# An encoder layer on eight cores: undivided F32 in place of hi and lo parts

## What was changed

No chunk is divided any more: `w_hi`, `w_lo` and all hi and lo copies of other operands are gone, and all products are plain F32 from the raw buffer. Keys, scores, mixing of x and the memory products have 128 columns stationary and are one F32 matmul each. Own-row chunks have the core's 64 rows stationary twice, on the left and on the right half of the array, each with 256 of the 512 columns; the weights' columns are laid out for that by the host. The accumulator is then 128 x 256, and `stage` and `fold` handle two tiles where they handled four. cc and ch add the two border rows with 32-column products. There are 14 raw buffers from the start and up to 19 later. The stream has a new order, up and down chunks alternate by block, wo and down chunks are halves of K over all 1024 columns. Layer norms work on 128 x 512, with mean and variance joined by small matmuls. The square of relu moves from GpSimd to ScalarE, the convolution to VectorE; small tables come in fewer loads.

```diff
-RAW = 7
-HI = 4
+SLOTS = 14
...
-chunk cc0 0; stage dq1; kT 0 2; split ch0 0; split ch0 1; kT 0 3
-chunk cc0 1; scores 0; scores 1; split dk1 0; exp 0; diag 0
...
+chunk cc0 1; stage cc0; scores 0; exp 0; diag 0
+chunk ch0 0; scores 1; exp 1; diag 1; turn_p 0
...
+chunk gl0 1; stage gl0; mix_x 2
+chunk gl1 0; fold gl0
...
-                act.activation(dest, raw[SLOT[c]][:], ACT.Copy).then_inc(hi_ready, 1)
...
-                dve.tensor_tensor(lo, raw[SLOT[c]][:], hi.bitcast(F32), ALU.subtract).then_inc(lo_ready, 1)
...
-            def three_pass(dst, lhs, rhs, start, stop):
-
-                pe.matmul(dst, lhs[0], rhs[0], start=start, stop=False)
-                pe.matmul(dst, lhs[0], rhs[1], start=False, stop=False)
-                return pe.matmul(dst, lhs[1], rhs[0], start=False, stop=stop)
...
+            def column_halves(dst, stationary, moving, start, stop):
+
+                for a in range(2):
+                    mm = pe.matmul(dst[a * T:(a + 1) * T], stationary[a], moving[a], start=start, stop=stop)
+                return mm
+
+            def keys(name, half, w):
...
+                for k, f in pairs:
...
+                    mm = pe.matmul(part[f][:], w[:, cols], tile(raw[SLOT[CHUNK_NO["xT", half]]], k),
+                                   start=half == 0 and k == 0, stop=half == 1 and k == KH - 1)
+                return mm
...
+                        mm = column_halves(dst[:, 0:HB], st, [w[:, k * NB + a * HB:k * NB + (a + 1) * HB] for a in range(2)],
+                                           start, stop and not conv)
+                        if conv:
+
+                            ends = xo[:, kk, TH - 32:TH]
+                            for f in range(4):
+                                at_col = k * NB + (0, 2, 1, 3)[f] * P
+                                mm = pe.matmul(dst[32 * f:32 * f + 32, HB:HB + P], ends, w[:, at_col:at_col + P], start=False,
+                                               stop=stop)
...
                 elif kind == "mix_x":
...
-                        mm = three_pass(part[f % 4][:], lhs, (pT_hi[:, k, :], pT_lo[:, k, :]), k == 0, k == S // P - 1)
+                        xr = raw[SLOT[CHUNK_NO["xr", k // 2]]]
+                        mm = pe.matmul(part[f % 4][:], xr[:, k % 2 * D + f * P:k % 2 * D + (f + 1) * P], pT[:, k, :], start=k == 0,
+                                       stop=k == S // P - 1)
```

More of the change, by code:

```diff
@@ L37 @@
 NB = 512
+HB = NB // 2
 HEADS = 8
@@ L75 @@
[L75 to L85, removed]
@@ L155 @@
[L155 to L163, removed]
-"""
-def read_schedule(order):
-    steps = order.replace("\n    ", " ").replace("\n", ";").split(";")
+STREAM = """
+xT 0; dk0 0; xT 1; dk0 1; dq0 0; dq0 1; cc0 0; cc0 1; ch0 0; ch0 1; dk1 0; dk1 1; dq1 0; dq1 1; cc1 0; cc1 1;
@@ new lines @@
+up4 0; up4 1; down3 0; down3 1; up5 0; up5 1; down4 0; down4 1; up6 0; up6 1; down5 0; down5 1; up7 0; up7 1;
+down6 0; down6 1; down7 0; down7 1
+"""
+ORDER = """
+chunk dk0 0; bias 0; bias 1
+chunk dk0 1; lam; kT 0; kT 1; kT 2; kT 3
+chunk dq0 0
+chunk dq0 1; stage dq0
+chunk cc0 0; fold dq0; band 0
+chunk cc0 1; stage cc0; scores 0; exp 0; diag 0
+chunk ch0 0; scores 1; exp 1; diag 1; turn_p 0
+chunk ch0 1; stage ch0; scores 2; exp 2; diag 2; turn_p 1; band 1
+chunk dk1 0; conv_turn 0; scores 3; exp 3; diag 3; turn_p 2
@@ new lines @@
+chunk dk1 1; conv 0; turn_p 3; kT 4; kT 5; kT 6; kT 7
+chunk dq1 0
+chunk dq1 1; stage dq1
+chunk cc1 0; fold dq1
+chunk cc1 1; stage cc1; scores 4; exp 4; diag 4
+chunk ch1 0; scores 5; exp 5; diag 5; turn_p 4
+chunk ch1 1; stage ch1; scores 6; exp 6; diag 6; turn_p 5
+chunk cb0 0; conv_turn 1; scores 7; exp 7; diag 7; turn_p 6; conv 1
+chunk cb0 1; stage cb0; turn_p 7
+chunk cb1 0; fold cb0; mix_x 0
+chunk cb1 1; stage cb1; mix_x 1
+chunk gl0 0; fold cb1
+chunk gl0 1; stage gl0; mix_x 2
+chunk gl1 0; fold gl0
@@ new lines @@
+chunk gl1 1; stage gl1; mix_x 3
+chunk mq0 0; fold gl1
+chunk mq0 1; stage mq0; mix_x 4
+chunk mq1 0; fold mq0
+chunk mq1 1; stage mq1; mix_x 5
+chunk mk0 0; fold mq1; z_stage 0 0; mix_x 6
+chunk mk1 0; z_fold 0 0; z_stage 1 0; mix_x 7
+chunk mk0 1; z_fold 1 0; z_stage 0 1
+chunk mk1 1; z_fold 0 1; z_stage 1 1
+chunk gl2 0; z_fold 1 1; m_scores 0
+chunk gl2 1; stage gl2; m_scores 1
+chunk dv0 0; fold gl2; m_turn 0
+chunk dv1 0; m_turn 1; mix_mem 0
+chunk dv0 1; stage dv0; mix_mem 1
+chunk dv1 1; stage dv1; mix_mem 2
@@ new lines @@
+chunk gl3 0; att_turn 0; mix_mem 3
+chunk gl3 1; stage gl3; att_turn 1
+chunk out0_0 0; fold gl3
+chunk out0_0 1; stage out0_0
+chunk out0_1 0; fold out0_0; lnrow 0
+chunk out0_1 1; stage out0_1; lnrow 1
+chunk gl4 0; fold out0_1
+chunk gl4 1; stage gl4; lnrow 2
+chunk mv0 0; fold gl4; lnrow 3
+chunk mv0 1; stage mv0
+chunk mv1 0; fold mv0
+chunk mv1 1; stage mv1
+chunk gl5 0; fold mv1
+chunk gl5 1; stage gl5
+chunk out1_0 0; fold gl5
+chunk out1_0 1; stage out1_0
+chunk out1_1 0; fold out1_0
+chunk out1_1 1; stage out1_1
@@ new lines @@
+chunk out2_0 0; fold out1_1
+chunk out2_0 1; stage out2_0
+chunk out2_1 0; fold out2_0
+chunk out2_1 1; stage out2_1; ax; pairs
+chunk wo0 0; fold out2_1
+chunk wo0 1
+chunk wo1 0
+chunk wo1 1; norm1; lnstat 0; turn_x1
+chunk up0 0
+chunk up0 1; stage up0
+chunk up1 0; fold up0
+chunk up1 1; stage up1
+chunk down0 0; fold up1
+chunk down0 1
+chunk up2 0
+chunk up2 1; stage up2
+chunk down1 0; fold up2
+chunk down1 1
+chunk up3 0
+chunk up3 1; stage up3
+chunk down2 0; fold up3
+chunk down2 1
+chunk up4 0
@@ L170, in read_schedule, with read_steps @@
+chunk up4 1; stage up4
+chunk down3 0; fold up4
+chunk down3 1
+chunk up5 0
+chunk up5 1; stage up5
+chunk down4 0; fold up5
+chunk down4 1
+chunk up6 0
+chunk up6 1; stage up6
+chunk down5 0; fold up6
+chunk down5 1
+chunk up7 0
+chunk up7 1; stage up7
+chunk down6 0; fold up7
+chunk down6 1
+chunk down7 0
+chunk down7 1; norm2; lnstat 1
+"""
+def read_steps(text):
+    steps = text.replace("\n", ";").split(";")
     return [tuple(int(w) if w.isdigit() else w for w in step.split()) for step in steps if step.strip()]
+SCHEDULE = read_steps(ORDER)
@@ L173 @@
+CHUNKS = read_steps(STREAM)
+CHUNK_NO = {s: i for i, s in enumerate(CHUNKS)}
 SPECIAL = ("xT", "xr", "mT", "mr")
[L174 to L189, removed]
@@ L192 @@
-JOIN = joining_chunks()
-def raw_slots():
-    queue, slots, before = [(i, None) for i in range(RAW)], [], []
-    for c in range(len(CHUNKS)):
-        slot, last = (RAW + JOIN.index(c), None) if c in JOIN else queue.pop(0)
+LAST = len(CHUNKS) - 1
+assert CHUNKS[LAST] == ("down7", 1)
+W_CHUNKS = [s[1:] for s in SCHEDULE if s[0] == "chunk"]
+W_NO = {s: i for i, s in enumerate(W_CHUNKS)}
+assert sorted(W_CHUNKS) == sorted(s for s in CHUNKS if s[0] not in SPECIAL)
+ACC_BLOCKS = [s[0] for s in W_CHUNKS if s[1] == 0 and s[0][:2] not in ("dk", "mk") and s[0][:4] != "down" and s[0] != "wo1"]
@@ new lines @@
+ACC_NO = {b: i for i, b in enumerate(ACC_BLOCKS)}
+STAGES = [s for s in SCHEDULE if s[0] == "z_stage" or s[0] == "stage" and ("fold", s[1]) in SCHEDULE]
+STAGE_NO = {s: i for i, s in enumerate(STAGES)}
+TURN_KINDS = ("bias", "fold", "scores", "conv_turn", "turn_p", "att_turn", "z_fold", "m_scores", "m_turn", "turn_x1",
+              "lnrow", "lnstat")
+TURN_JOBS = [s for s in SCHEDULE if s[0] in TURN_KINDS]
+TURN_NO = {s: i for i, s in enumerate(TURN_JOBS)}
+PART_STEPS = [s for s in SCHEDULE if s[0] in ("mix_x", "mix_mem") or s[0] == "chunk" and s[1][:2] in ("dk", "mk")]
@@ new lines, in part_banks, with part_use, gone @@
+def part_banks(step):
+    if step[0] == "mix_x":
+        return (step[1] % 4,)
+    if step[0] == "mix_mem":
+        return (step[1],)
+    if step[1][:2] == "mk":
+        return (2 * step[2] + int(step[1][2]),)
+    return (0, 1, 2, 3) if step[2] == 0 else ()
+def part_use(step, bank):
+    return sum(bank in part_banks(s) for s in PART_STEPS[:PART_STEPS.index(step)])
+def gone(chunk):
+    special = {"xT": ("chunk", "dk1", 1), "xr": ("mix_x", 7), "mT": ("m_scores", 1), "mr": ("mix_mem", 3)}
+    return SCHEDULE.index(special.get(chunk[0], ("chunk", *chunk)))
@@ new lines @@
+OPENED_BY = [("scores", HEADS - 1)] * 4 + [("mix_x", 7)]
+CLOSED_BY = {SLOTS - 2: ("mix_mem", 0), SLOTS - 1: ("mix_x", 7)}
+def raw_slots():
+    free = [(-1, slot, None) for slot in range(SLOTS)]
+    free += [(SCHEDULE.index(step), SLOTS + i, step) for i, step in enumerate(OPENED_BY)]
+    slots, before = [], []
+    for chunk in CHUNKS:
+        free.sort()
+        at = next(i for i, f in enumerate(free) if f[1] not in CLOSED_BY or gone(chunk) < SCHEDULE.index(CLOSED_BY[f[1]]))
+        _, slot, step = free.pop(at)
@@ L200, in raw_slots @@
         slots.append(slot)
-        before.append(last)
-        queue.append((slot, c))
+        before.append(step)
+        free.append((gone(chunk), slot, SCHEDULE[gone(chunk)]))
     return slots, before
@@ L207, with build @@
 SLOT_USE = [SLOT[:c].count(s) for c, s in enumerate(SLOT)]
[L208 to L229, removed]
```

(226 more changed lines are left out.)

1241 lines of the change are left out of this document (384 added, 857 removed).

## The program it belongs to

```python
proj = x @ w_in                       # (512,1024) @ (1024,11264): conv ch, cb, cc; dq, dk, dv; mq; gates gl
out_a = (c_b * conv3(c_c * c_h)) @ w_conv_out
# differential attention, 8 heads x 2 x 64, relative bias
p = softmax(q1 k1 + bias) - lam * softmax(q2 k2 + bias)
out_b = (rms_norm(p @ v) * (1 - lam_init)) @ w_diff_out
mk, mv = split(mem @ w_mem_kv)        # 256 memory tokens, 4 heads of 256
out_c = (softmax(mq mk) @ mv) @ w_mem_out
merged = sigmoid(gl) gates times out_a, out_b, out_c, summed
x = layer_norm(ALPHA * x + merged @ w_o)
x = layer_norm(ALPHA * x + square(relu(x @ w_mlp1)) @ w_mlp2)
```

## The kernel as it stood

| | before |
|---|---|
| time, median of 3 runs | 380.08 us (379.7 to 383.67) |
| the profiled execution's span | 381.4 us |
| TensorE (PE) busy | 332.2 us, 87% |
| weight loads (PEld) busy | 252.8 us, 66% |
| VectorE (DVE) busy | 274.1 us, 72% |
| ScalarE (ACT) busy | 237.8 us, 62% |
| HBM read | 110.96 MB, 292 GB/s over the span |
| chain that ended last | PE 43%, DVE 14%, DMA 12%, ACT 8% |
| ScalarE hi parts (L584) | 81 of 128x2048, 153.3 us busy |
| VectorE lo parts (L781) | 81 of 128x2048, 184.8 us busy |

### One profiled run, no edit

The page is one execution under the profiler, slowest core; times in us unless marked ns, Lnnn a source line. Parts: engine busy times, 40 slices in busy tenths (PEclk is TensorE's granted clock), DMA queues, the critical chain, the costliest instruction groups (busy, mean ns, idle before and its releaser), DMA issues.

```text
span 381.4 us, 4244 instructions; the slowest of 8 cores (365.1 to 381.4 us)
## 1 busy us (share of the span) xinstructions
PE 332.2 (87%) x1576; PEld 252.8 (66%) x1576; DVE 274.1 (72%) x275; ACT 237.8 (62%) x273; POOL 31.4 (8%) x33
## 2 busy tenths in 40 slices
PE   3948999999989999997899999866749979999991
PEld 2826867777666888876766688735527865886850
DVE  2258698655999936557676969854898992877956
ACT  3446586545769566485779578743739963876801
POOL 2000100130050000000000000000000240241200
PEclk9998999999999999998999999996976887888886
DMA  7999899895899999969999999999999999999401
GB/s 177 250 342 343 247 317 314 282 270 155 261 322 334 332 347 351 335 250 298 300 336 335 338 346 342 268 334 333 339 342 351 336 346 348 336 330 330 150 0 28
DMA packets 18035, 111.50 MB, mean 292 GB/s; under 512 B 2616, under 2 KB 2872, under 8 KB 5280
## 3 DMA queue, kind: packets, MB, share of 16 engines
q1 hardware_dynamic: 17248, 107.82, 85.1%
q0 software_dynamic: 768, 3.43, 4.0%
HBM read 110.96 MB, written 0.28 MB: 292 GB/s over the span
## 4 chain that ended last, share of the span: by engine, by line
PE 43%; DVE 14%; DMA 12%; ACT 8%; issue 2%; SPq 0%; DVEq 0%; ACTq 0%
DMA raw<-stream 12%; PE acc L1065 8%; PE acc L1066 8%; DVE w_lo L781 6%; ACT w_hi L584 4%; PE part L1065 4%; PE part L1066 3%; PE part L1056 3%; PE part L1058 3%; PE part L1057 3%; PE part L1064 3%; PE acc L1064 2%; PE turn L1205 1%; PE turn L1207 1%; PE part L1148 1%
## 5 line engine op out<-in xcount | busy, mean ns | idle before, releaser
L781 DVE TENSOR_TENSOR w_lo<-raw,w_hi 128x2048 fp32r<-128x2048 f32 x81 | 184.8, 2307 | 54.1 <-ACT w_hi L584 53.9
L584 ACT ACTIVATE w_hi<-raw 128x2048 fp32r<-128x2048 f32 x81 | 153.3, 1911 | 35.6 <-DMA raw<-stream 16.8
L1065 PE MATMUL acc<-w_hi,x_hl 128*128 128x512 f32 x152 | 66.2, 436 | 5.9 <-DVE x_lo L891 3.1
L1066 PE MATMUL acc<-w_lo,x_hl 128*128 128x512 f32 x152 | 63.7, 419 | 0.0
L1065 PEld LDWEIGHTS acc<-w_hi,x_hl 128*128 128x128 f32 x152 | 31.6, 208 | 14.3 <-issue 4.0
L1066 PEld LDWEIGHTS acc<-w_lo,x_hl 128*128 128x128 f32 x152 | 31.6, 208 | 6.8 <-issue 0.6
L1056 PE MATMUL part<-xT_hi,w_hi 128*128 128x512 f32 x64 | 26.3, 412 | 7.0 <-DVE w_lo L786 6.6
L600 ACT ACTIVATE stage<-acc 128x512 f32<-128x512 f32 x28 | 16.5, 590 | 16.5 <-PE acc L1066 13.4
L1058 PE MATMUL part<-xT_hi,w_lo 128*128 128x512 f32 x64 | 25.9, 404 | 0.0
L1057 PE MATMUL part<-xT_lo,w_hi 128*128 128x512 f32 x64 | 25.9, 404 | 0.0
L558 POOL TENSOR_TENSOR hs<-relu 128x256 f32<-128x256 f32 x8 | 16.5, 2068 | 106.1 <-ACT relu L633 106.1
(11 more groups left out here) (206 smaller groups left out, 566.5 us busy)
## 6 DMA issues: line engine op xcount, KB each, us to landing
raw<-stream SPq DMA_DIRECT2D x99, 1024.0 KB, 14.6
raw<-stream SPq DMA_DIRECT2D x12, 256.0 KB, 7.7
band<-bias_rows POOLq DMA_DIRECT2D x4, 512.0 KB, 7.8
ln_sb<-ln_rows POOLq DMA_DIRECT2D x1, 1024.0 KB, 14.6
xo_raw<-xo SPq DMA_DIRECT2D x1, 264.0 KB, 12.0
rows<-x_rows POOLq DMA_DIRECT2D x1, 256.0 KB, 9.0
out<-rows SPq DMA_DIRECT2D x2, 128.0 KB, 2.3
lam_in<-lam_p SPq DMA_DIRECT2D x1, 128.0 KB, 7.7
```

Source lines behind the costliest of these rows:

```text
L584: act.activation(dest, raw[SLOT[c]][:], ACT.Copy).then_inc(hi_ready, 1)
L781: dve.tensor_tensor(lo, raw[SLOT[c]][:], hi.bitcast(F32), ALU.subtract).then_inc(lo_ready, 1)
L1065: pe.matmul(dst, lhs_hl, rhs[0], start=start, stop=False)
L1066: return pe.matmul(dst, lhs_hl, rhs[1], start=False, stop=stop)
```

## Expected

TensorE was taken as the limit for most of the span, with the DMA engines full there too. 380 us plus 12 of work minus 24 of idle time gives 368, less 2 for clock 366 us; range 350 to 382.

## Timing with the edit

Run time went down by 5.2%.

The kernel after takes 360.17 us (median; 379.89 us for the kernel before on the same chip). The ratio is 0.948, with a 95% interval from 0.943 to 0.953: 5.2% faster.

What follows compares the result with a forecast made beforehand.

Steps and rivals of the forecast that it cites:

- TensorE is the limit for most of the span: Where the change acts, TensorE bounds most of the span: busy 36.91 of 40 us from 300 to 340 us.
- An own-row chunk costs the same in F32 with 64 columns on each half: Roughly 90 own-row chunks on TensorE: 1.82 us in two divided passes, 1.89 us in plain F32 on alternate halves.
- Keys and mixing of x cost 22 us more: Keys and mixing of x on TensorE go from three passes to four: 96 products times 0.227 us, 22 us more.
- TensorE gains about 12 us of work: TensorE's busy time over the kernel: longer products added, cheaper folds taken off, about 12 us more work.
- the clock, put at 2 us: A steadier TensorE may lose a little less granted clock: 2 us saved, 368 to 366 us.
- the folds of up: Folds of the up chunks on TensorE turn two tiles instead of four: 9.1 us falls to about 2.5 us.
- 27 us of longer products: Extra TensorE time in plain F32: 22 us for keys and mixing of x, about 5 us for scores and memory products.
- 8 us of folds: Folds other than those of up, turning two tiles instead of four, save TensorE about 8 us.
- 25 us of 49 us idle time stay: TensorE idle time: about 25 of 49 us stays, in first load, both norms and the end; 24 us goes.
- More buffers let transfers run ahead of the key phase: More buffers let transfers run ahead of the longer key phase; no separate size was given.
- Switching between array widths adds several us in the convolution chunks: Part of the slow case: array width switches in the convolution chunks add several us; no own chance given.
- the slow side: Second half keeps its clock and idle time, width switches cost, 27 us paid: about 390 us; slower by over 1%: 0.16.

## Afterwards

### Why the prediction was right

366 us with a range of 350 to 382 us was forecast, and 360.2 us measured. The main cause of the gain is that TensorE no longer waits for what VectorE and ScalarE do in line with the division of chunks. Its waits for these two engines fell from 35.7 to 5.7 us. Ahead of the first norm its idle time fell from 36.7 to 9.5 us, which, less 12.7 us of longer work, is 14.5 us of the 24.3 us gained on the profiled execution. With passes of the same size on both engines put back two chunks ahead of TensorE, and TensorE waiting for them, the changed kernel took 389.4 us, against 363.0 us with as many buffers and no passes; without TensorE's wait for the passes it still took 385.4 us; with the passes over the chunk just in use, and no product waiting, 366.1 us. So it is not the load of these engines, and only for the smaller part the wait for the divided data: it is mostly steps that TensorE needs (copies out of PSUM, softmax, norm) standing behind passes of 1.9 and 2.3 us.

The other 9.8 us were gained behind the first norm, and there the clock is the likely cause, though no run held it fixed. The slowest core of the kernel before had a clock of 0.77 there and took 97.5 us; the one core that had 0.95 took 84.2 us (280.9 to 365.1 us), which is less than the 87.7 us of the kernel after. Clock alone does not make the whole gain: in the runs compared here, cores of the kernel before at a mean clock of 0.945 to 0.955 took 368.0 to 378.1 us, and cores of the kernel after at 0.947 to 0.950 took 353.2 to 357.3 us.

Point by point:

- *TensorE is the limit for most of the span.* Right up to the first norm (259.9 of 269.4 us busy). Behind it the kernel after is limited by transfers: 14.3 us of waits for the stream, at 344 GB/s from 300 to 340 us. This was not forecast. The Trainium skill, "HBM Reference", Specifications (TRN2), gives about 358 GB/s as effective per core; the trace agrees roughly, a little below it, with 343 to 344 GB/s on each of the eight cores from 280 to 340 us.
- *An own-row chunk costs the same in F32 with 64 columns on each half.* Right: 1.88 us, for 1.82 us in two passes. The Trainium skill, "TensorEngine Tiling (Array Packing)", Key Properties, says that tiles of the array work independently; by that rule the halves run at the same time, and the trace agrees: 32 instructions of the same 256 columns over the whole width of the array took 7.8 us, 3.9 us for 16, and the 16 on the halves took 1.88 us.
- *Keys and mixing of x cost 22 us more.* Somewhat too much: a key chunk took 13.79 us, which is 0.862 us a product for the 0.908 us assumed and the 0.681 us of three passes before, so the keys' 64 products cost about 12 us more, not 14.5. That the cost is real was shown by leaving a quarter of these products out: 345.4 us, 14.8 us less.
- *TensorE gains about 12 us of work.* Over the whole it lost 6.2 us (332.2 to 326.0). The term that was mis-sized is the clock, put at 2 us. Behind the first norm the granted clock rose from 0.77 to 0.95 and the work fell by 19.0 us, of which the folds of up were to give about 6.6. Ahead of the norm the work rose by 12.7 us, where the terms forecast for that part (27 us of longer products less 8 us of folds) add up to 19 us; the clock rose there too, from 0.97 to 1.00, which over 247 us is about 7 us as an estimate. Folds gave back a little less than forecast: together, those of the memory products too, they fell from 26.3 to 14.9 us, 11.4 us for 14.6 us. That 12.7 us is near 12 us is chance.
- *25 us of 49 us idle time stay.* 31.1 us stayed (357.1 less 326.0), because part of what the clock gave back was spent waiting for transfers. The two errors partly cancel: -6.2 and -18.1 us where +10 (with the clock's 2 us) and -24 us were forecast, a sum of -24.3 us on the profiled execution, and -19.7 us on the medians, for the -14 us forecast. That the time came out within 6 us of the forecast is in part this luck.
- *More buffers let transfers run ahead of the key phase.* Right and now priced: with five buffers fewer the time rose by 12.2 us, to 372.4 us, though the first norm came only 0.9 us later.
- *Switching between array widths adds several us in the convolution chunks* was named only for the slow side. It is there: a cc or ch chunk takes 3.76 us, where three passes of 12 products at 0.227 us took 2.72 us, together 8 us for the eight chunks. The border rows' own products are in that sum. The Trainium skill, "TensorEngine Tiling (Array Packing)", Key Properties, says that a change of tiling mode drains TensorE; the four instructions on the halves start 0.58 us ahead of the quarters' here, for 0.47 us in a plain chunk, which is in line with it. No run took the switch out by itself.

What stays open: the new order of steps and the shorter norms were not tried alone, and the small operands' hi and lo parts, for which TensorE waited 11.2 us before, were not put back. The passes put back stand in the new order, not in that of the kernel before, so the 26.4 us are their price there. Why the clock kept up better behind the first norm is not shown.

### What to carry to other kernels

A helper pass that no product waits for can still cost nearly as much as one that is waited for (22.4 us for 26.4 us here), if copies out of PSUM or norm steps stand behind it in the engine's program: look at what is queued behind long instructions before counting their engine as free. Where all weights stream past once, work on TensorE early in the kernel reaches the end through full buffers, so a buffer more (2.4 us each here on average from 9 to 14, and 1.4 us each from 12 to 14) and a shorter early phase count, even if the end waits for transfers. After such a gain look again at what ends the kernel: here it moved from TensorE to the stream.

### What the runs showed of the hardware

The granted clock went with the time in one kernel and not in the other. Cores of the kernel before, then of the kernel after, each in the profiled execution:

```profile
core 0: 381.4 us, clock 0.921
...
core 4: 365.1 us, clock 0.966
```

```profile
core 1: 357.1 us, clock 0.987
...
core 4: 353.7 us, clock 0.947
```

Before, core 4 alone had 1.00 from 300 to 340 us, where core 0 had 0.79, and it ended 16.3 us ahead of core 0. Ahead of that stretch core 0's TensorE had been busy for 31.7 of 40 us and core 4's for 31.3 us, so its work does not tell the two apart. After, core 4 had 0.81 from 280 to 340 us and was busy for 58.2 of these 60 us, where core 1 with 1.00 was busy for 48.0 us; it ended first all the same, since the time that core 1 spent waiting for the stream took the loss. A kernel whose end is set by transfers is less at the mercy of the clock: that is likely part of the gain in the slowest core, though no run held the clock fixed to price it.

Filling the idle time of VectorE and ScalarE (from 14% each to 63% and 54%) changed TensorE's busy time by 0.4 us on the slowest core, against the same kernel and buffers without the passes.
